# Last column unit of the second input projection, cut into four pieces that TensorE issues between the first attention heads

## The chip, the core and the metric

One NeuronCore of one Trainium2 chip runs the kernel; no other core takes part. The metric is the device time of one execution in microseconds (us), the median over runs. The inputs lie in HBM, the one output goes back there, and one launch does everything.

## What is computed

The reference chains two transformer-like blocks over one sequence of 256 tokens with 1024 features, in float32. The change touches only the mixer of the second block, layer 0. It normalises the rows, multiplies by an input projection, splits the result into queries, keys, values, an output gate, forget logits and a pooling input, runs eight heads of "forgetting" attention and a causal pooling at four widths, and multiplies both by an output projection:

```
def _fox_pool_mixer(h, w_in, f_bias, q_gain, k_gain, pool_w, pool_scale, w_out):
    proj = h @ w_in
    q, k, v, og, f_logit, u = jnp.split(proj, SPLITS, axis=-1)
    q, k = rmsnorm per head of q, k;  log_f = log_sigmoid(f_logit + f_bias);  cum = cumsum(log_f)
    attn = forgetting_attention(q, k, v, cum) * sigmoid(og)
    pool = _multiscale_causal_pool(u, pool_w, pool_scale)
    return jnp.concatenate([attn, pool], axis=-1) @ w_out
```

(The lines on q, k, log_f and cum are condensed.) The head logits are `q @ k.T * scale + cum[query] - cum[key]`, masked to earlier tokens, and go through a softmax.

## The kernel before, in words

The program is written out by hand for each engine: the order of the statements in an engine's function is the order in which the engine works, and semaphores tie the engines together. Nothing schedules the instructions anew.

**Projections in three matmuls.** Weights are streamed from HBM by the SP queue as tiles of 128x2048 float32 into a ring of six slots (`ring`). ScalarE (ACT) rounds each tile to the fast matmul type (`round_tile`, L1733 to L1739, into `high`, `twin_r` or `arena_r`), VectorE (DVE) subtracts to get the remainder (`rest_of_tile`, L2370 to L2374, into `ring_lo`), and TensorE (PE) makes three matmuls of 128x512 per chunk: high by high, high by rest, low by high (`three`, L838 to L844). A column unit of 512 columns is two tiles and, with two blocks of 128 tokens and four chunks per tile, 48 matmuls (`product_tok`, L846). The input projection `hy_in` has five such units: q, k, v, og and, last, the pooling input u. Unit u works on tiles 2u and 2u+1, and its results are `hy_in` 2u and 2u+1, one for each block of tokens. `hy_out` is the output projection with two units.

**Accumulator banks.** PSUM has eight banks, `ps[:, b, :]`. Every result of a stage is numbered, and its bank follows from a running count over all stages modulo 8 (`bank`, L357). `claim` (L371) makes TensorE wait until the bank's previous result was read, `filled` announces a result, `full` waits for it.

**Attention.** For head h TensorE makes `logits(h)` (L1396 to L1406, four matmuls: L1402 and L1403 add the cumulated forget gates from triangular matrices `fgate`, L1404 and L1405 add q by k). VectorE masks them and takes the row maximum (`row_max`, L2920 to L2929), ScalarE takes two exponentials (L2112, L2114), TensorE transposes the three blocks of weights (`turn_weights`, L1408; the transposes are L931), ScalarE copies them out (`turned_weights`, L2106), TensorE multiplies them by v (`attended`, L1417), and VectorE divides and gates (`attend`, L2931 to L2939). TensorE's order is logits 0, logits 1, transposes 0, and then for each h: logits h+2, attended h, transposes h+1. After head 6 come the four pooling products, which read u, and beside head 7 their mixing products (L901); then `attT` transposes the attended values, ScalarE and VectorE make their high and low parts (L2129, L2951, L2955), and `hy_out` begins.

**The order around the change.** TensorE: units 0 to 3 of `hy_in`, the transposes of q and k (`qkT`, 16 at L931), unit 4, then the heads, whose first logits wait for all 24 pieces of `fgate` and for the copies of `qkT`. VectorE, after q and k are scaled (`qk_ready`, L2910): the rest of `hy_in` tile 8, the 24 multiplications that make `fgate` (L2914 to L2916), the rests of `hy_in` tile 9 and of `hy_out` tiles 0 and 1, two memsets, and then the heads. ScalarE: the scaled copies of the results `hy_in` 0 to 7 (L2097), the table for Exp (L1805), four copies of `qkT` (L1721), the rounding of `hy_out` 0 and 1, the copies of `hy_in` 8 and 9, and then the heads.

Of the kernel before, what the change touches and what calls it, by code (L numbers as in the profile page):

```python
# [26 lines left out]
ACT = mybir.ActivationFunctionType  # L27
# [44 lines left out]
               ("ada2", 8), ("gate2a", 2), ("h2T", 4), ("router", 3), ("gate2b", 2), ("moe", 0), ("a0T", 4), ("f", 3), ("hy_in", 10), ("qkT", 4),  # L72
               ("att", 24), ("pool", 4), ("mix", 4), ("attT", 2), ("hy_out", 4), ("f0T", 4), ("r0T", 4),
               ("rw_r", 4), ("rw_k", 4), ("rw_v", 4), ("lw", 1), ("la", 1), ("lg", 2), ("w2", 4), ("a2", 4),
               ("g2", 4), ("L", 4), ("PC", 1), ("artT", 8), ("bT", 4), ("kT", 4), ("rk", 117),
               ("yoT", 4), ("rw_o", 4), ("f1T", 4)]

# [212 lines left out]
def build(nc, a, out, dbg=None):  # L290

    with ExitStack() as ctx:
# [63 lines left out]

        def bank(stage, i):  # L357
            if stage == "moe":
                return BANKS - MOE_BANKS + i % MOE_BANKS
            return (UNITS[stage] + i) % BANKS  # L360

        def use(stage, i):
            if stage == "moe":
                return units_in_bank(UNITS["moe"], bank(stage, i)) + i // MOE_BANKS
            moe = len(MOE) // MOE_BANKS if UNITS[stage] >= UNITS["moe"] and bank(stage, i) >= BANKS - MOE_BANKS else 0
            return (UNITS[stage] + i) // BANKS + moe
# [34 lines left out]

        def units_in_bank(n, b):

            return (n - b + BANKS - 1) // BANKS

# [417 lines left out]
        def _(pe):  # L823
# [138 lines left out]
            def experts(stage):  # L962
# [62 lines left out]
                def banks_read(banks=range(BANKS)):  # L1025
                    units = UNITS[TURNED.get(stage, "moe")]
                    for b in banks:
                        moe = len(MOE) // MOE_BANKS if stage != "moe" and b >= BANKS - MOE_BANKS else 0
                        pe.wait_ge(sem(f"ps_read{b}"), units_in_bank(units, b) + moe)
# [355 lines left out]
            for u in range(5):  # L1385
# [10 lines left out]
            def logits(h):  # L1396
# [3 lines left out]
                claim(pe, "att", 3 * h)  # L1400
                q_h, k_h = qT[base:base + HD, pair, :], kTm[base:base + HD, pair, :]
# [22 lines left out]
            pe.wait_ge(sem("fgate"), 24)  # L1424
            all_read(pe, "qkT", 4)
            logits(0)
            logits(1)
            turn_weights(0)
            for h in range(FOX_H):
                if h + 2 < FOX_H:  # L1430
                    logits(h + 2)
                if h == FOX_H - 1:
# [278 lines left out]
        def _(act):  # L1711
# [367 lines left out]
            for i in range(10):  # L2079
# [10 lines left out]
                if i == 8:  # L2090
                    act.wait_ge(sem(f"w_used{slot('hy_in', 7)}"), (TILES["hy_in"] + 7) // SLOTS + 1)
                    round_tile("hy_out", 0)
# [1304 lines left out]
```

## Time and profile before

| | |
|---|---|
| median of 3 runs | 1840.51 us (1840.09 to 1841.83) |
| the profiled execution: its time | 1838.22 us |
| its span | 1836.2 us |
| PE busy | 1716.7 us, 93% |
| DVE busy | 916.9 us, 50% |
| ACT busy | 667.4 us, 36% |
| granted TensorE clock, mean | 0.973 |

The span is counted from the first to the last record of the profile, and every start time below is in microseconds from its beginning. The execution's own time is 2.0 us longer than its span. The mixer's stretch that the change touches lies between 1090 and 1150 us. A granted clock of 1.00 is TensorE's upper level (2.4 GHz) and 0.50 the lower one (1.2 GHz).

### The profile page before, as it was taken

What the parts mean: (1) busy time and instruction counts of PE and PEld (TensorE: products, weight loads), DVE (VectorE), ACT (ScalarE), POOL (GpSimd) and SP (SyncE); (2) the same over time, 40 slices, a digit from 0 to 9 for tenths busy, and PEclk for the clock granted to TensorE, in tenths of its full rate; (3) what the DMA queues carried; (4) which work ended last, traced back from release to release, by engine and by line L of the source; (5) the groups of instructions that cost most, each with busy time, mean ns of one, the idle gap of its engine ahead of it and who ended that gap; (6) DMA issues with size and microseconds to landing.
All of it is one profiled execution on the core that took longest, in us unless ns stands there. A gap on an engine that the chain in (4) does not pass through costs nothing.

```text
span 1836.2 us, 31524 instructions
## 1 busy us (share of the span) xinstructions
PE 1716.7 (93%) x12778; PEld 1242.2 (68%) x12778; DVE 916.9 (50%) x1356; ACT 667.4 (36%) x950; POOL 292.8 (16%) x152
## 2 busy tenths in 40 slices
PE   6999999999889999999999798899989979989998
PEld 3899998788444444444444486788867659968887
DVE  4276842756832121122112685655458685675443
ACT  3445446542401121121112374444444253244432
POOL 1378877300010000000000000000000003300000
PEclk8999999999979999999999899899999989989999
DMA  9555552055798999999989651445544400025542
GB/s 373 184 184 184 184 184 92 30 227 203 289 424 329 420 412 423 407 366 424 423 348 425 268 183 46 178 168 198 206 174 158 149 1 27 4 92 183 202 169 86
DMA packets 52902, 414.52 MB, mean 226 GB/s; under 512 B 8501, under 2 KB 8533, under 8 KB 12449
## 3 DMA queue, kind: packets, MB, share of 16 engines
q1 hardware_dynamic: 44768, 391.14, 54.5%
q0 software_dynamic: 7584, 19.86, 2.9%
q8 instruction: 95, 1.56, 0.4%
q10 hardware_dynamic: 416, 1.66, 0.2%
q14 instruction: 39, 0.31, 0.0%
HBM read 549.99 MB, written 2.10 MB: 301 GB/s over the span
## 4 chain that ended last, share of the span: by engine, by line
PE 83%; DVE 9%; ACT 3%; issue 2%; DMA 1%; POOL 0%; DVEq 0%; ACTq 0%; SPq 0%; POOLq 0%
PE ps L1146 14%; PE ps L842 10%; PE ps L843 10%; PE ps L844 10%; PE ps L1165 7%; PE ps L883 5%; PE ps L885 5%; PE ps L884 5%; PE ps L1179 3%; PE ps L1551 3%; PE ps L901 3%; PE ps L1132 2%; DVE ring_lo L2374 1%; PE ps L1587 1%; PE ps L931 1%
## 5 line engine op out<-in xcount | busy, mean ns | idle before, releaser
L843 PE MATMUL ps<-ring_lo,arena_r 128*128 128x512 f32 x888 | 350.0, 394 | 0.0
L1146 PE MATMUL ps<-arena 128*32 128x512 f32 (+1 forms) x880 | 234.2, 595 | 1.3 <-issue 1.3
L885 PE MATMUL ps<-arena_r,ring_lo 128*128 128x256 f32 x768 | 217.3, 283 | 0.0
L842 PE MATMUL ps<-arena_r 128*128 128x512 f32 x528 | 210.3, 398 | 2.1 <-DVE arena_r L2400 2.1
L844 PE MATMUL ps<-arena_r 128*128 128x512 f32 x528 | 206.7, 392 | 0.0
L1146 PE MATMUL ps<-ring,arena 128*32 128x512 f32 (+1 forms) x704 | 204.8, 594 | 0.9 <-issue 0.5
L843 PEld LDWEIGHTS ps<-ring_lo,arena_r 128*128 128x128 f32 x888 | 169.5, 191 | 34.1 <-issue 0.5
L2374 DVE TENSOR_TENSOR ring_lo<-ring,arena_r 128x2048 fp32r<-128x2048 f32 x66 | 150.7, 2291 | 76.7 <-ACT arena_r L1738 76.7
L2824 DVE SCALAR_TENSOR_TENSOR arena<-ps,arena 128x256 f32<-128x256 f32 x36 | 17.4, 484 | 296.8 <-ACT arena L1876 296.8
L1738 ACT ACTIVATE high<-ring 128x2048 fp32r<-128x2048 f32 x62 | 118.5, 1915 | 117.5 <-PE ps L883 71.7
L883 PE MATMUL ps<-arena_r,high 128*128 128x256 f32 x528 | 150.9, 286 | 2.4 <-DVE ring_lo L2374 1.3
L884 PE MATMUL ps<-arena_r,high 128*128 128x256 f32 x528 | 149.4, 283 | 0.0
L885 PEld LDWEIGHTS ps<-arena_r,ring_lo 128*128 128x128 f32 x768 | 147.3, 192 | 0.0
L1738 ACT ACTIVATE arena_r<-ring 128x2048 fp32r<-128x2048 f32 x66 | 126.0, 1920 | 40.7 <-DMA ring<-in_weights 40.7
L715 POOL TENSOR_TENSOR ring_lo<-ring,high 128x2048 fp32r<-128x2048 f32 x26 | 120.5, 4634 | 86.6 <-ACT high L1738 86.6
L1146 PE MATMUL ps<-spare,arena 128*32 128x512 f32 (+1 forms) x336 | 119.9, 593 | 3.8 <-issue 3.8
L1165 PE MATMUL ps<-arena 128*32 128x512 f32 (+1 forms) x440 | 119.4, 593 | 1.8 <-issue 1.8
L766 POOL DMA_INDIRECT arena<-h_rows,arena x36 | 35.9, 998 | 496.9 <-PE ps L1132 396.0
L842 PEld LDWEIGHTS ps<-arena_r 128*128 128x128 f32 x528 | 99.6, 189 | 22.1 <-issue 2.8
L844 PEld LDWEIGHTS ps<-arena_r 128*128 128x128 f32 x528 | 99.5, 189 | 21.0
L1165 PE MATMUL ps<-ring,arena 128*32 128x512 f32 (+1 forms) x352 | 104.9, 593 | 2.5 <-issue 2.1
L883 PEld LDWEIGHTS ps<-arena_r,high 128*128 128x128 f32 x528 | 101.3, 192 | 5.8 <-issue 2.2
(490 smaller groups left out, 3307.7 us busy)
## 6 DMA issues: line engine op xcount, KB each, us to landing
ring<-in_weights SPq DMA_DIRECT2D x183, 1024.0 KB, 4.8
arena<-in_moe_gu SPq DMA_DIRECT2D x53, 2048.0 KB
ring<-in_moe_gu SPq DMA_DIRECT2D x34, 2048.0 KB
arena<-in_moe_dn SPq DMA_DIRECT2D x53, 1024.0 KB
ring<-in_moe_dn SPq DMA_DIRECT2D x34, 1024.0 KB
spare<-in_moe_gu SPq DMA_DIRECT2D x17, 2048.0 KB
twin<-in_moe_dn SPq DMA_DIRECT2D x17, 1024.0 KB
arena<-in_ln POOLq DMA_DIRECT2D x2, 1024.0 KB, 7.5
```

The costliest lines, as they stand in the source:

```text
L715: pool.tensor_tensor(ring_lo[:, s, :], ring[:, s, :], hi_of(stage, i).bitcast(F32), ALU.subtract).then_inc(sem(f"w_split{s}"), 1)
L842: head = pe.matmul(dst, hi, w, start=start, stop=False, skip_group_check=True)
L843: pe.matmul(dst, hi, rest, start=False, stop=False, skip_group_check=True)
L844: return head, pe.matmul(dst, lo, w, start=False, stop=stop, skip_group_check=True)
L883: head = pe.matmul(dst, w, hi[:, k, :], start=(k == 0), stop=False)
L884: pe.matmul(dst, w, lo[:, k, :], start=False, stop=False)
L885: mm = pe.matmul(dst, rest, hi[:, k, :], start=False, stop=(k == count - 1))
L901: mm = pe.matmul(dst, lhs, rhs, start=(n == 0), stop=(n == len(pairs) - 1))
L1146: mm = pe.matmul(pb("moe", mu("gu", i))[at, :], x_cols[:, k, at], gu_w[s % SETS][:, k * 512:(k + 1) * 512], start=(k == 0), stop=(k == KC ...
L1165: mm = pe.matmul(pb("moe", mu("y", i, n))[at, :], hid_cols[:, i % 2, f, at], dn_w[s % SETS][:, f * D + n * 512:f * D + n * 512 + 512], sta ...
L1738: fn(hi_of(stage, i), ring[:, s, :], ACT.Copy).then_inc(sem(f"w_hi{s}"), 1)
L2374: tt(ring_lo[:, s, :], ring[:, s, :], hi_of(stage, i).bitcast(F32), S).then_inc(sem(f"w_split{s}"), 1)
```

## The change

The last unit of `hy_in` leaves its place before the heads. `pooled_input(n)` issues it in four pieces of 12 matmuls: pieces 0 and 1 take tile 8 for the first and second block of tokens, pieces 2 and 3 take tile 9. Piece 0 comes after logits 1, pieces 1, 2 and 3 after logits 2, 3 and 4. The 24 multiplications for `fgate` are spread over VectorE's heads, three at a time, and each `logits(h)` waits for its own three. VectorE's rests of `hy_in` 8 and 9 and of `hy_out` 0 and 1 stand between head work; ScalarE rounds `hy_out` 1 within head 3, and copies out `hy_in` 8 and 9 within head 4. For the banks, the two results of `hy_in` that stay open hold two banks, the results of the heads go round the other six, and a table gives each unit its bank; the results after the heads keep the banks that they had.

```
+def attention_units():
+
+    order = [("hy_in", 8, 0), ("hy_in", 9, 1)]
+    order += [("att", i, 2 + i % 6) for i in range(24)]
+    order += [("pool", g, g) for g in range(4)]
+    order += [("mix", g, g) for g in range(4)]
+    return order + [("attT", 0, 4), ("attT", 1, 5)]
...
-            for u in range(5):
+            for u in range(4):
                 product_tok("hy_in", (hT_hi, hT_lo), 2 * u, 2 * u)
...
+                pe.wait_ge(sem("fgate"), 3 * h + 3)
...
-            pe.wait_ge(sem("fgate"), 24)
+            def pooled_input(n):
+
+                half, t = n // 2, n % 2
+                if half == 0:
+                    claim(pe, "hy_in", 8 + t)
+                if t == 0:
+                    split("hy_in", 8 + half)
+                for k in range(4 * half, 4 * half + 4):
+                    head, mm = three(pb("hy_in", 8 + t), (hT_hi[:, k, tokens(t)], hT_lo[:, k, tokens(t)]), "hy_in",
+                                     8 + half, slice((k % 4) * 512, (k % 4 + 1) * 512), k == 0, k == KC - 1)
+                    if k == 4 * half:
+                        carry(head)
+                if half:
+                    filled(mm, "hy_in", 8 + t)
+                if n == 1:
+                    used(mm, "hy_in", 8)
+                if n == 3:
+                    used_late("hy_in", 9)
+
             all_read(pe, "qkT", 4)
             logits(0)
             logits(1)
+            pooled_input(0)
             turn_weights(0)
             for h in range(FOX_H):
                 if h + 2 < FOX_H:
                     logits(h + 2)
+                if h < 3:
+                    pooled_input(h + 1)
...
-            for i in range(10):
+            for i in range(8):
...
-                if i == 8:
-                    act.wait_ge(sem(f"w_used{slot('hy_in', 7)}"), (TILES["hy_in"] + 7) // SLOTS + 1)
-                    round_tile("hy_out", 0)
-                    act.wait_ge(sem(f"w_used{slot('hy_in', 8)}"), (TILES["hy_in"] + 8) // SLOTS + 1)
-                    round_tile("hy_out", 1)
...
+                scaled_projection(i)
+            warm(ACT.Exp)
+            copy_units("qkT", 4, lambda i: buf(10)[:, i * 512:(i + 1) * 512])
+            act.wait_ge(sem(f"w_used{slot('hy_in', 7)}"), (TILES["hy_in"] + 7) // SLOTS + 1)
+            round_tile("hy_out", 0)
...
+                if h == 3:
+                    act.wait_ge(sem(f"w_used{slot('hy_in', 8)}"), (TILES["hy_in"] + 8) // SLOTS + 1)
+                    round_tile("hy_out", 1)
+                if h == 4:
+                    scaled_projection(8)
+                    scaled_projection(9)
...
+            gate_triangles(0)
+            gate_triangles(1)
+            rest_of_tile("hy_in", 8)
             row_max(0)
+            gate_triangles(2)
             row_max(1)
+            gate_triangles(3)
+            rest_of_tile("hy_in", 9)
             for h in range(FOX_H):
+                if h + 4 < FOX_H:
+                    gate_triangles(h + 4)
                 if h + 2 < FOX_H:
                     row_max(h + 2)
                 attend(h)
+                if h in (1, 5):
+                    rest_of_tile("hy_out", h // 4)
```

**TensorE, from the last transpose of q and k on.** Before (the first matmuls of unit 4 follow at once; a `[waits ...]` names the semaphores that an instruction waits for):

```order
L931 MATMUL ps<-cst,arena 128x128 [waits ps_read2]
L931 MATMUL ps<-cst,arena 128x128 x3
L842 MATMUL ps<-twin_r,arena_r 128x512 [waits w_split5,ps_read6,ps_read5]
L843 MATMUL ps<-ring_lo,arena_r 128x512
L844 MATMUL ps<-twin_r,arena_r 128x512
```

Now, at the same place (L959 is the transpose, L1429 the first matmul of `logits`, L870 the first of `three`):

```order
L959 MATMUL ps<-cst,arena 128x128 [waits ps_read0]
L959 MATMUL ps<-cst,arena 128x128 x3
L1429 MATMUL ps<-arena,cst 128x384 [waits ps_read0,ps_read3,ps_read7,fgate,ps_read6,ps_read5]
L1430 MATMUL ps<-arena,cst 128x128
L1431 MATMUL ps<-arena 128x128
L1432 MATMUL ps<-arena 128x256
L1429 MATMUL ps<-arena,cst 128x384 [waits fgate,ps_read6]
L1430 MATMUL ps<-arena,cst 128x128
L1431 MATMUL ps<-arena 128x128
L1432 MATMUL ps<-arena 128x256
L870 MATMUL ps<-twin_r,arena_r 128x512 [waits w_split5,ps_read1]
L871 MATMUL ps<-ring_lo,arena_r 128x512
```

The logits of heads 0 and 1 have moved ahead of the unit's first piece, and directly behind the transposes of q and k; `ps_read5`, `6`, `7` and `0` are ScalarE's four copies of those transposes.

**VectorE, from `qk_ready` on, as it is now** (L2968 to L2970 make a head's `fgate`, L2429 a tile's rest, L2978 to L2981 are a head's row maximum). Before, the rest of tile 8, all 24 multiplications, three more rests and the two memsets stood ahead of the first L2978:

```order
L2994 MEMSET arena 128x128 [waits dve_order]
L2968 TENSOR_SCALAR arena<-cst,small 128x128 [waits dve_order]
L2969 TENSOR_SCALAR arena<-cst,small 128x128 [waits fgate]
L2970 TENSOR_SCALAR arena<-cst,small 128x128 [waits fgate]
L2968 TENSOR_SCALAR arena<-cst,small 128x128 [waits fgate]
L2969 TENSOR_SCALAR arena<-cst,small 128x128 [waits fgate]
L2970 TENSOR_SCALAR arena<-cst,small 128x128 [waits fgate]
L2429 TENSOR_TENSOR ring_lo<-ring,twin_r 128x2048 [waits w_hi5,fgate]
L2978 COPY arena<-ps 128x128 [waits ps_full3]
```

The gates of two heads and one rest remain ahead of head 0; the others have moved behind it.

**TensorE, end of the heads and start of `hy_out`.** Before (the last rows but one are the transposes `attT`, the last row is the first matmul of `hy_out`):

```order
L931 MATMUL ps<-cst,arena 128x128 [waits ps_read3,ps_read2]
L931 MATMUL ps<-cst,arena 128x128 x3
L931 MATMUL ps<-cst,arena 128x128 [waits ps_read4]
L931 MATMUL ps<-cst,arena 128x128 x3
L842 MATMUL ps<-high,arena_r 128x512 [waits lo_catT,w_split1,ps_read6,ps_read5]
```

Now:

```order
L959 MATMUL ps<-cst,arena 128x128 [waits ps_read5,ps_read0]
L959 MATMUL ps<-cst,arena 128x128 x3
L959 MATMUL ps<-cst,arena 128x128 [waits ps_read6]
L959 MATMUL ps<-cst,arena 128x128 x3
L870 MATMUL ps<-high,arena_r 128x512 [waits lo_catT,w_split1,ps_read6,ps_read5]
```

A transpose claims its bank, so `attT` lay in banks 3 and 4 and lies in banks 5 and 6 now, and the first results of `hy_out` go to banks 5 and 6 in both. There the last reader was ScalarE's copy of a pooling result before, and is VectorE's subtraction from `attT` (L2955) now.

## Rows read from the trace of the kernel before

**Rows 1.** The page, chain that ended last: shares of the span by engine

```profile
PE 83%; DVE 9%; ACT 3%; issue 2%; DMA 1%; POOL 0%; DVEq 0%; ACTq 0%; SPq 0%; POOLq 0%
```

**Rows 2.** Timeline of PE: start us, us, engine, line, operation, count [idle before <-releaser]

```profile
1094.34 1.91 PE L931 MATMUL ps<-cst,arena 128*128 128x128 f32 x16
1096.01 0.48 PE L842 MATMUL ps<-twin_r,arena_r 128*128 128x512 f32 x1
...
1102.38 0.50 PE L842 MATMUL ps<-high,arena_r 128*128 128x512 f32 x1 [0.66 <-DVE ring_lo L2374]
```

**Rows 3.** Timeline of PE, from the first logits to the end of head 5

```profile
1107.97 0.81 PE L1402 MATMUL ps<-arena,cst 128*128 128x384 f32 x2
...
1109.77 0.91 PE L1402 MATMUL ps<-arena,cst 128*128 128x384 f32 x2
...
1112.90 0.55 PE L931 MATMUL ps<-cst,arena 128*128 128x128 f32 x3 [1.14 <-ACT arena L2114]
...
1115.33 0.88 PE L1417 MATMUL ps<-arena 128*128 128x64 f32 x6 [0.17 <-ACT arena L2106]
1116.05 0.50 PE L931 MATMUL ps<-cst,arena 128*128 128x128 f32 x3
1116.38 0.81 PE L1402 MATMUL ps<-arena,cst 128*128 128x384 f32 x2
...
1122.88 0.81 PE L1402 MATMUL ps<-arena,cst 128*128 128x384 f32 x2
...
1134.80 1.44 PE L1417 MATMUL ps<-arena 128*128 128x64 f32 x6 [1.90 <-ACT arena L2106]
```

**Rows 4.** Waits of PE, 1096 to 1149: who for whom, us in total, times, longest

```profile
PE ps L1417 <- ACT arena L2106: 3.7, 7, 1.9
```

**Rows 5.** Timeline of ACT, around the copies of the transposed q and k

```profile
1094.62 0.69 ACT L2097 ACTIVATE arena<-ps,small 128x512 f32<-128x512 f32 x1 [0.78 <-PE ps L844]
1095.33 1.28 ACT L1805 ACT_TABLE_LOAD   x1
...
1096.86 2.49 ACT L1721 ACTIVATE arena<-ps 128x512 f32<-128x512 f32 x4
```

**Rows 6.** Timeline of DVE, from the first piece of `fgate` to head 0

```profile
1092.31 0.28 DVE L2914 TENSOR_SCALAR arena<-cst,small 128x128 f32<-128x128 f32 x1
...
1100.03 4.49 DVE L2374 TENSOR_TENSOR ring_lo<-ring,high 128x2048 fp32r<-128x2048 f32 x2
...
1109.95 0.29 DVE L2926 COPY arena<-ps 128x128 f32<-128x128 f32 x1 [2.83 <-PE ps L1405]
...
1111.45 0.17 DVE L2929 TENSOR_SCALAR small<-small 128x2 f32<-128x2 f32 x1
```

**Rows 7.** Timeline of ACT, head 1: exponentials and copy of head 0's weights

```profile
1113.63 0.40 ACT L2112 ACTIVATE arena<-arena,small 128x128 f32<-128x128 f32 x1 [0.79 <-DVE small L2929]
...
1114.79 0.49 ACT L2106 ACTIVATE arena<-ps 128x384 f32<-128x384 f32 x1
```

**Rows 8.** Timeline of DVE, end of the heads

```profile
1147.16 1.23 DVE L2951 TENSOR_TENSOR arena_r<-arena,arena_r 128x1024 fp32r<-128x1024 f32 x1 [2.52 <-ACT arena_r L2126]
1148.42 1.42 DVE L2955 TENSOR_TENSOR arena_r<-ps,arena_r 128x512 fp32r<-128x512 f32 x2
```

**Rows 9.** Timeline of PE, start of `hy_out`

```profile
1148.64 0.77 PE L842 MATMUL ps<-high,arena_r 128*128 128x512 f32 x1 [2.37 <-DVE arena_r L2951]
```

**Rows 10.** Busy time of PE by stretches: us, PE busy, PEclk (granted clock), DMA share, GB/s

```profile
1134.80:1138.20 3.40, 3.40 (x11) 0.52 0.00 0
...
1148.60:1152.00 3.40, 3.36 (x8) 0.50 0.00 0
1152.00:1172.20 20.20, 20.20 (x89) 1.00 0.46 157
1172.20:1174.50 2.30, 0.03 (x1) 1.00 0.00 0
...
1175.90:1182.60 6.70, 5.60 (x17) 0.50 1.00 418
```

More of the change, by code:

```diff
@@ L76 @@
                ("yoT", 4), ("rw_o", 4), ("f1T", 4)]
+def attention_units():
[4 more added lines that the diff above has]
+    return order + [("attT", 0, 4), ("attT", 1, 5)]
+MIXED_UNITS = {"heads": attention_units()}
 def starts(stages):
@@ L354, in build, with place_units, place @@
         ident, le, gt, ones = const("ident"), const("le"), const("gt"), const("ones")
+        bank_of, use_of, used_before = {}, {}, {}
+        def place_units():
+            uses, at = [0] * BANKS, 0
+            def place(stage, i, b):
+                bank_of[stage, i], use_of[stage, i] = b, uses[b]
+                uses[b] += 1
+            for stage, count in UNIT_STAGES:
+                used_before[stage] = list(uses)
+                if stage == "moe":
+                    for i in range(len(MOE)):
+                        place(stage, i, BANKS - MOE_BANKS + i % MOE_BANKS)
+                elif stage in MIXED_UNITS:
+                    for name, i, b in MIXED_UNITS[stage]:
+                        place(name, i, (at + b) % BANKS)
+                    at += len(MIXED_UNITS[stage])
+                else:
+                    for i in range(count):
+                        place(stage, i, at % BANKS)
+                        at += 1
+        place_units()
         def bank(stage, i):
-            if stage == "moe":
-                return BANKS - MOE_BANKS + i % MOE_BANKS
-            return (UNITS[stage] + i) % BANKS
+            return bank_of[stage, i]
         def use(stage, i):
[L363 to L366, printed above, removed]
+            return use_of[stage, i]
         def pb(stage, i):
@@ L400, in all_read @@
                 was_read(eng, stage, i)
-        def units_in_bank(n, b):
-            return (n - b + BANKS - 1) // BANKS
         def slot(stage, i):
@@ L1025, in banks_read @@
                 def banks_read(banks=range(BANKS)):
-                    units = UNITS[TURNED.get(stage, "moe")]
                     for b in banks:
-                        moe = len(MOE) // MOE_BANKS if stage != "moe" and b >= BANKS - MOE_BANKS else 0
-                        pe.wait_ge(sem(f"ps_read{b}"), units_in_bank(units, b) + moe)
+                        pe.wait_ge(sem(f"ps_read{b}"), used_before[TURNED.get(stage, "moe")][b])
                 if stage != "moe":
@@ L2078, in _, with scaled_projection @@
             hy = [q_tok, k_tok, v_tok, og, u_tok]
-            for i in range(10):
+            def scaled_projection(i):
+                act.wait_ge(sem("hy_scale"), i % 2 + 1)
+                full(act, "hy_in", i)
+                step.read(fn(hy[i // 2][:, i % 2, :], pb("hy_in", i), ACT.Sigmoid if i // 2 == 3 else ACT.Copy,
+                             scale=sml("hs", 1, i % 2)), "hy_in", i)
+            for i in range(8):
                 if i == 2:
@@ L2910, in _, with gate_triangles @@
             step(tt(qk[:, 16:32, :], qk[:, 16:32, :], rows(rows2[:, FOX_H + HD:FOX_H + 2 * HD], 16), M), "qk_ready")
-            rest_of_tile("hy_in", 8)
-            for h in range(FOX_H):
+            def gate_triangles(h):
                 lf0, lf1 = lf[:, h:h + 1], lf[:, FOX_H + h:FOX_H + h + 1]
```

11 lines of the change are left out of this document (removed), and 2 rows, old and new, of the table UNIT_STAGES.

## The prediction, made before the changed kernel ran

> **What bounds the kernel now.** I read the chain of waits first. TensorE holds 83% of the chain that ended last [rows 1], so time is won or lost where TensorE stops. I then read the timelines of the stretch that the change touches, engine by engine, and last the granted clock there.
>
> In TensorE's timeline the transposes of q and k start at 1094.34, and unit 4 starts at 1096.01 without a pause; its second tile begins at 1102.38 after a stop of 0.66 us, for which VectorE's rest of tile 9 was late [rows 2]. The first logits start at 1107.97 [rows 3]. While unit 4 ran, two long jobs were hidden under it. ScalarE loaded the table for Exp and made its four copies of the transposed q and k, until 1096.86 + 2.49 = 1099.35 [rows 5]. VectorE made the 24 pieces of fgate from 1092.31 to 1100.03, 0.32 us each [rows 6].
>
> In the heads TensorE is nearly full. It stops 1.14 us before the first transposed weights, and seven times, 3.7 us in all, for ScalarE's copy of the weights; 1.90 us of that is the last one, at 1134.80 [rows 3, 4]. Two heads take 1122.88 - 1116.38 = 6.50 us [rows 3]. Behind the heads TensorE stops 2.37 us until the first part of the output projection's input is ready [rows 9]. So between 1096.01 and the last stop before head 6 there are 0.66 + 1.14 + 1.8 = 3.6 us of stops that pieces of a product could fill, and 1.90 us behind them.
>
> **The change part by part.** The sum is made against the profiled execution: 1838.22 us, of which 1836.2 are its span. The median of the three runs is 1840.51, 2.3 us above it.
>
> *Logits directly behind the transposes.* TensorE finishes the transposes at 1096.01, and the first logits need ScalarE's four copies, which nothing in the change makes earlier: ScalarE still copies result 7 at 1094.62, loads the table, and ends at 1099.35 [rows 2, 5]. What covered this wait, unit 4, is gone. TensorE stands still for 3.3 us. The gates of heads 0 and 1 are not late: `qk_ready` lies one rest of a tile before 1092.31, near 1090.1, and 6 x 0.32 behind the memsets ends before 1093 [rows 6].
>
> *TensorE's work from there.* After 1099.35 I expect no stop until the logits of head 5 are done, so I add up occupations, each the distance between starts. Logits take 1109.77 - 1107.97 = 1.80, `attended` 0.72, three transposes 0.33 [rows 3]. The second tile of unit 4 took 1107.97 - 1102.38 = 5.59 for 24 matmuls [rows 2, 3], so a piece of 12 is 2.8. Six logits 10.8, four pieces 11.2, three `attended` 2.2 and four sets of transposes 1.3 make 25.5. The logits of head 5 end at 1124.85; before it was 1122.88 + 1.80 = 1124.68. The term is **+0.2**: what the pieces fill is what the new stop costs. Each piece also puts two more changes of matmul type in the queue; the first matmul behind one took 0.48 to 0.50 us [rows 2], about 0.1 more than the others, and I keep 0 to 0.5 for four pieces in the range.
>
> *Does VectorE keep up?* Work that stood ahead of the heads stands among them: six of the eight triples of fgate, at 0.97 us, and four rests of tiles, at 4.49 / 2 = 2.25 us [rows 6]. A head's maximum takes 1111.62 - 1109.95 = 1.7 us [rows 6]. The tight place is head 4: `attend(1)`, the rest of `hy_out` 0 and a triple, 4.0 us in all, stand between `attended(1)` and that maximum, which starts some 2 us after its logits are done. From there the maximum, the exponentials and the copy take 1.7 + 1.2 + 0.5 = 3.4 [rows 6, 7], while TensorE has piece 3, head 2, a set of transposes and the logits of head 5, 2.8 + 0.7 + 0.3 + 1.8 = 5.6. The two come out even: cost 0, with up to 1 us in the range. After head 5's logits the order is the old one, at the old 6.50 us per two heads, and the stop before `attended(6)` stays. ScalarE's rounding of `hy_out` 1 and its two copies (2 x 0.69 [rows 5]) wait for pieces 1 and 3, done by then, and fall where it waits for VectorE. The two ring slots of the unit are released 9 to 16 us later; their next tiles belong to the stage behind `hy_out`, whose own 20 us [rows 10] are a cover, and a tile lands in 4.8 us by the page: cost 0. The SP queue holds nothing else that is urgent, and POOL has no work here.
>
> *The clock.* TensorE's three stops of about 2 us here and right behind were each followed by the lower level. After the 1.90 us at 1134.80 the granted clock was 0.52 over 3.4 us; after the 2.37 us it was 0.50 from 1148.60 to 1152.00, and full from then on; after the 2.3 us from 1172.20 (and some work) it was 0.50 for 6.7 us [rows 3, 9, 10]. The 1.14 us before head 0 had no such end. The new stop is 3.3 us, longer than the three that lost the clock. A stretch of 3.4 us at half speed does the work of 1.7, and the logits and pieces behind it are work without a stop, so I take **+1.7**. The ends are 0 (as behind 1.14 us) and +3.4 (as behind 1172). This cost is not in the profile of before at this place.
>
> *The banks.* The rows of TensorE's order show `hy_out` waiting for banks 5 and 6, and `attT` now lies in them. Before, the first matmul had to wait only for `lo_catT`, VectorE's subtraction ending at 1148.39, and it started at 1148.64. Now it waits for L2955 too, 1148.42 + 1.42 = 1149.84 [rows 8, 9]. Its second tile needed L2955 in any case, but the first did not. The start moves to 1149.9 or 1150.1, by 1.2 to 1.45: **+1.3**. Nothing hides it, since TensorE runs through the whole output projection (1152.00:1172.20, busy 20.20 [rows 10]).
>
> The sum is 0.2 + 1.7 + 1.3 = **+3.2 us**: 1841.4 for the execution profiled, 1843.7 as a median.
>
> The trace puts the stops that can be filled at 3.6 us, and the new stop at 3.3. The Trainium skill, Perfetto Trace Analysis, section Optimization Strategy, says that a kernel whose busiest engine changes over time may gain from interleaving the regimes. By it alone the time would fall by the 3.6 us of stops; it says nothing of the cover that is taken away, and by the rows that nearly balances it. The same page, section Matmuls, asks that independent groups rotate through different PSUM banks; that speaks against the bank that `attT` now shares with `hy_out`, and row and rule lead to the same +1.3.
>
> **The rivals.**
>
> *A, the forecast:* stop, half clock and bank, +3.2. Alone it runs from +2.3 to +4.5.
>
> *B, slower by more than 0.2%:* the lower clock lasts twice as long. The place is the start of `hy_out`. The stop there grows from 2.37 to about 3.6 us, and behind the stop at 1172.20 the lower level held for 6.7 us instead of 3.4 [rows 10]. If it outlasts the first 3.4 us here, or behind the transposes, it costs another 1.7: +4.9, 1845.4. Against it: behind both earlier stops, followed by unbroken matmuls, it held 3.4.
>
> *C, the clock holds at the new stop:* +0.2 + 1.3 = +1.5, 1842.0. For it: work of 1.9 us right before the stop and continuous matmuls after it. Against it: three shorter stops lost the clock.
>
> *D, the change earns its stops:* TensorE gets through the transposes' copies without standing, or the stops are filled at no price, and the time falls by up to 3.6 us, to 1836.9. This is what the rule on interleaving says. Against it are rows 5: the last copy ends at 1099.35 and `logits(0)` reads it. For a gain the bank's 1.3 would have to be hidden too.
>
> *E, VectorE becomes the bound of the heads:* each head from 3 to 5 waits on its maximum. By the tight place above it costs up to 1 us a head, +3 at most, on top of C: +4.5.
>
> **How the numbers follow.** 0.2% is 3.7 us, about what a measurement of this kernel can tell from no change. Chances: A 0.50, B 0.18, C 0.18, D 0.07, E 0.07. A lies within 3.7 us in two thirds of its own spread. Slower by over 0.2% is then 0.17 + 0.18 + 0.06 of the others, about 0.40; faster by over 0.2% needs more than all stops, 0.03; within it is 0.57. The time is A's, 1843.7. The range leaves out most of D and the ends of B and E: from C with its clock kept and 1 us of scatter (the three runs spread over 1.7 us), 1840.8, to B with the same, 1846.5.
>
> **What would show it.** In the changed profile, TensorE should stop about 3.3 us before the first logits, released by ScalarE's copies; the granted clock should read about 0.50 for 3.4 us behind it; head 5's logits should end near 1126.5; the stop before `attended(6)` should still be there, about 2 us; and the first matmul of `hy_out` should be released by L2955's successor and start near 1151.8, against 1148.64. The forecast is wrong if the logits start before 1099, if the clock stays full, or if the output projection starts before 1150.

## The result, and the profile after

| | before | changed |
|---|---|---|
| median of 17 runs each | 1840.2 us (1837.77 to 1846.05) | 1843.56 us (1842.03 to 1848.08) |
| ratio, 95% interval | | 1.0021 [1.0014, 1.0028] |
| the profiled execution: its time, its span | 1838.22, 1836.2 us | 1842.62, 1840.6 us |
| granted TensorE clock, mean | 0.973 | 0.975 |

The changed kernel is slower by 0.21%, some 3.4 us by the medians. TensorE's share of the chain that ended last rose from 83% [rows 1] to 85%:

```profile
PE 1717.1 (93%) x12778; PEld 1243.4 (68%) x12778; DVE 917.4 (50%) x1356; ACT 667.7 (36%) x950; POOL 293.1 (16%) x152
...
PE 85%; DVE 8%; ACT 2%; issue 2%; DMA 1%; POOL 0%; DVEq 0%; ACTq 0%; SPq 0%; POOLq 0%
```

The timeline of TensorE in the changed kernel, from the transposes of q and k to the output projection (L959 transposes, L1429 starts a head's logits, L870 starts a product, L1444 is `attended`, L929 the mixing products; the number in brackets is the stop before the row; the rows at 1129.28 and 1131.09 are head 5's logits and head 3's `attended`):

```profile
1095.32 1.91 PE L959 MATMUL ps<-cst,arena 128*128 128x128 f32 x16
1100.68 0.88 PE L1429 MATMUL ps<-arena,cst 128*128 128x384 f32 x2 [3.46 <-ACT arena L1769]
...
1129.28 0.81 PE L1429 MATMUL ps<-arena,cst 128*128 128x384 f32 x2
...
1131.09 0.88 PE L1444 MATMUL ps<-arena 128*128 128x64 f32 x6
...
1134.71 0.88 PE L1444 MATMUL ps<-arena 128*128 128x64 f32 x6 [0.69 <-ACT arena L2155]
...
1141.20 0.88 PE L1444 MATMUL ps<-arena 128*128 128x64 f32 x6 [2.06 <-ACT arena L2155]
...
1150.00 0.65 PE L929 MATMUL ps<-arena 128*128 128x256 f32 x2
1151.13 1.09 PE L959 MATMUL ps<-cst,arena 128*128 128x128 f32 x8 [0.48 <-DVE arena L2989]
1155.19 0.47 PE L870 MATMUL ps<-high,arena_r 128*128 128x512 f32 x1 [2.97 <-DVE arena_r L3017]
```

Three things are to be seen against rows 2, 3 and 9. The first logits are preceded by a stop of 3.46 us that ScalarE's copies (L1769) end. The stop before head 6's `attended` is still there, 2.06 us against 1.90. And the stop before `hy_out` is 2.97 us instead of 2.37, with a later releaser: L3017, the second subtraction behind `attT`. The first subtraction, which was the releaser of before [rows 8, 9], ends at 1152.41 + 1.23 = 1153.64, some 1.5 us before `hy_out` starts, in VectorE's timeline:

```profile
1152.41 1.23 DVE L3013 TENSOR_TENSOR arena_r<-arena,arena_r 128x1024 fp32r<-128x1024 f32 x1 [1.34 <-ACT arena_r L2181]
1153.68 1.42 DVE L3017 TENSOR_TENSOR arena_r<-ps,arena_r 128x512 fp32r<-128x512 f32 x2
```

TensorE's busy time and granted clock by stretches (start:end, length, busy time, clock, DMA share, GB/s) tell the rest:

```profile
1097.20:1100.68 3.48, 0.03 (x2) 1.00 0.64 266
1101.50:1111.80 10.30, 10.30 (x27) 0.51 0.00 0
1142.50:1145.90 3.40, 3.40 (x10) 0.53 0.00 0
1156.20:1159.50 3.30, 3.30 (x10) 0.52 0.00 0
1182.50:1189.20 6.70, 4.99 (x25) 1.00 1.00 415
```

Behind the new stop the clock fell to its lower level and stayed there for 10.3 us. The 3.4 us at half clock behind the next two long stops are those of before [rows 10]. The last row is a stretch that before ran at 0.50 for 6.7 us, behind a stop of the same 2.29 us; here it ran at 1.00.

**The difference, added up.** I take the stretch from the first transpose of q and k to the first matmul of `hy_out`, and with half of its low-clock time taken off for what it would be at full clock. That last is approximate, since part of the low clock can fall into a stop.

| | whole | at the lower clock | without half of that |
|---|---|---|---|
| before, 1094.34 to 1148.64 | 54.30 | 3.4 | 52.6 |
| changed, 1095.32 to 1155.19 | 59.87 | 10.3 + 3.4 | 53.0 |

The stretch is 5.57 us longer: 5.15 of clock and some 0.4 of work and stops. It began 0.98 later, upstream of any edit, and the span as a whole is 4.4 longer; so 1840.6 - 1836.2 - 5.57 - 0.98 = -2.15 us came back behind it. That is about what the stretch at 1182.50 saves by keeping the full clock. Before, TensorE worked 5.60 us at 0.50 there [rows 10], half of which is 2.8; the next stop for VectorE grew by 0.63, from the first row to the second, which leaves 2.2:

```profile
1178.97 0.77 PE L842 MATMUL ps<-arena_r 128*128 128x512 f32 x1 [1.01 <-DVE arena_r L2400]
```
```profile
1185.30 0.47 PE L870 MATMUL ps<-arena_r 128*128 128x512 f32 x1 [1.64 <-DVE arena_r L2455]
```

### The profile page after: what moved, and what is told of

Read it like the earlier page. It is cut to its first block, busy times and chain, and to the rows that moved or that the text cites. A ratio compares the mean times of both kernels' runs of the same rounds, so it can differ in the third digit from the quotient of the medians.

```text
span 1840.6 us, 31530 instructions
## 1 busy us (share of the span) xinstructions
PE 1717.1 (93%) x12778; PEld 1243.4 (68%) x12778; DVE 917.4 (50%) x1356; ACT 667.7 (36%) x950; POOL 293.1 (16%) x152
## 4 chain that ended last, share of the span: by engine, by line
PE 85%; DVE 8%; ACT 2%; issue 2%; DMA 1%; POOL 0%; DVEq 0%; ACTq 0%; SPq 0%; POOLq 0%
PE ps L1172 14%; PE ps L870 11%; PE ps L872 11%; PE ps L871 11%; PE ps L1191 7%; PE ps L911 5%; PE ps L913 5%; PE ps L912 5%; PE ps L1205 3%; PE ps L1599 3%; PE ps L929 2%; PE ps L1158 2%; PE ps L1635 1%; DVE ring_lo L2429 1%; PE ps L959 1%
## 5 line engine op out<-in xcount | busy, mean ns | idle before, releaser
L870 PE MATMUL ps<-arena_r 128*128 128x512 f32 x528 | 209.4, 397 | 3.3 <-DVE arena_r L2455 3.3
L2429 DVE TENSOR_TENSOR ring_lo<-ring,arena_r 128x2048 fp32r<-128x2048 f32 x66 | 150.7, 2291 | 75.1 <-ACT arena_r L1786 75.0
L870 PEld LDWEIGHTS ps<-arena_r 128*128 128x128 f32 x528 | 99.1, 188 | 22.9 <-issue 3.7
L1172 PEld LDWEIGHTS ps<-arena 128*32 128x32 f32 (+1 forms) x880 | 66.1, 118 | 58.0 <-issue 58.0
```

Source lines behind the costliest of these rows:

```text
L870: head = pe.matmul(dst, hi, w, start=start, stop=False, skip_group_check=True)
L1172: mm = pe.matmul(pb("moe", mu("gu", i))[at, :], x_cols[:, k, at], gu_w[s % SETS][:, k * 512:(k + 1) * 512], start=(k == 0), stop=(k == KC ...
L2429: tt(ring_lo[:, s, :], ring[:, s, :], hi_of(stage, i).bitcast(F32), S).then_inc(sem(f"w_split{s}"), 1)
```

## The experiments

Each kernel is compared with the kernel before, run beside it on the same chip; medians stand beside the ratio and its 95% interval, and the ratio is not simply the quotient of two medians. The kernel before had medians of 1840.15 us beside the runs whose names begin with a, 1841.03 beside b and 1840.04 beside c. "Stretch" is the one defined above, read like the two columns behind it from one profile of each kernel. "Rest" is the span less the start of the first transposes behind `hy_out`; its clock is the level behind those transposes (0.50 for 6.8 us, or 1.00).

| kernel | median | ratio to before | stretch | of it at low clock | rest, its clock |
|---|---|---|---|---|---|
| before | see above | 1 | 54.30 | 3.4 | 661.6, 0.50 |
| changed | 1843.56 | 1.0021 [1.0014, 1.0028] | 59.87 | 13.7 | 659.5, 1.00 |
| a1_banks_apart | 1841.9 | 1.0008 [0.9995, 1.0021] | 58.52 | 13.6 | 658.8, 1.00 |
| a2_filler | 1841.1 | 1.0003 [0.9994, 1.0012] | 56.39 | 6.8 | 658.6, 1.00 |
| a3_piece_first | 1841.68 | 1.0002 [0.9992, 1.0013] | 56.82 | 6.8 | 659.0, 1.00 |
| a4_banks_only | 1839.89 | 0.9997 [0.9987, 1.0006] | 54.44 | 3.4 | 661.0, 0.50 |
| b1_all_repairs | 1836.01 | 0.9971 [0.9960, 0.9981] | 51.87 | 6.8 | 661.4, 0.50 |
| b2_pieces_and_rests | 1838.3 | 0.9982 [0.9971, 0.9994] | 53.04 | 3.4 | 659.1, 1.00 |
| b3_piece_behind_stop | 1844.46 | 1.0015 [1.0004, 1.0027] | 59.26 | 10.2 | 659.6, 1.00 |
| b4_copies_first | 1841.25 | 1.0007 [0.9996, 1.0018] | 53.59 | 3.4 | 658.6, 1.00 |
| c1_banks_spread | 1835.92 | 0.9981 [0.9973, 0.9990] | 54.79 | 6.8 | 658.8, 1.00 |
| c2_changed_again | 1844.25 | 1.0029 [1.0017, 1.0040] | 59.85 | 13.7 | 659.0, 1.00 |
| c3_stop_alone | 1843.59 | 1.0020 [1.0011, 1.0029] | 59.99 | 10.2 | 659.5, 1.00 |

The last column matters for every ratio. The rest took 661.0 to 661.6 us in the three profiles that fell to the lower level behind the same stop of 2.29 us, and 658.6 to 659.6 in the ten that didn't. No kernel was edited there, and why the clock held in some is open. How often the kernel before falls there in its other executions isn't known either, so 2 to 3 us of a gain or loss in the medians can come from this place and not from the stretch.

### The stop alone, and the changed kernel again

c3 is the kernel before with one wait added ahead of the last unit; c2 is the changed kernel, unchanged, run beside the same kernel before. (The recorded expectations count the units from one: their unit 5 is unit 4 of this text.)

```
             for u in range(5):
+                if u == 4:
+                    all_read(pe, "qkT", 4)
                 product_tok("hy_in", (hT_hi, hT_lo), 2 * u, 2 * u)
```

> The kernel before with one wait more: TensorE waits for ScalarE's four copies of the transposed q and k before unit 5 of the input projection instead of behind it. Order, banks and everything else are untouched; it is the new stop alone, where unit 5 covered it. Theory: the stop is 3.3 us, the stop of 0.66 us before the second tile goes, so 2.7 us, and 1.7 us more when the lower clock follows: 3 to 4.5 us above the kernel before. Rival (TensorE's time at this place is not on the path, since the 24 pieces of fgate end only at 1100): less than 1 us.

> The changed kernel once more, for a second profile and more rounds. Theory: 3.4 us above the kernel before, a stop of 3.5 us before the first logits, and behind it a lower clock that lasts 3.4 or 10.3 us, whichever it is in this execution; the stretch from the first transpose to the output projection is 53 us plus half of what the clock is low there. Rival (the clock at the stop was an accident of one profile): the granted clock stays at 1.00 behind the stop.

c3 measured 1.0020 [1.0011, 1.0029]: +3.5 us by the medians, as much as the whole change cost. Its stop is 3.40 us, and behind it the clock was low for 3.4 us (TensorE's timeline and a stretch):

```profile
1103.85 0.47 PE L842 MATMUL ps<-twin_r,arena_r 128*128 128x512 f32 x1 [3.40 <-ACT arena L1723]
```
```profile
1104.80:1108.20 3.40, 3.40 (x10) 0.56 0.00 0
```

c2 repeated the changed kernel's profile closely, the long low clock among it:

```profile
1100.73 0.88 PE L1429 MATMUL ps<-arena,cst 128*128 128x384 f32 x2 [3.45 <-ACT arena L1769]
```
```profile
1101.50:1111.80 10.30, 10.30 (x26) 0.51 0.00 0
```

Its stretch is 5.7 us longer than before and its rest 2.2 us shorter, which makes the same 3.5. So the loss of the cover suffices for a loss of the measured size. It is not shown that it is the same loss part by part: c3 keeps the stops in the heads, and its low clock was split, 3.4 us behind the stop and 6.8 around `attended(6)`, where the changed kernel had 10.3 and 3.4.

### What the stop costs: filled, shortened, or followed by other work

a2 fills the stop with 13 matmuls of 128x512 whose result is overwritten; it is work added, of 3.2 us, and nothing else.

```
+            claim(pe, "hy_in", 9)
+            split("hy_in", 8)
+            for n in range(13):
+                pe.matmul(pb("hy_in", 9), hT_hi[:, n % 4, tokens(0)], hi_of("hy_in", 8)[:, (n % 4) * 512:(n % 4 + 1) * 512],
+                          start=True, stop=True, skip_group_check=True)
             all_read(pe, "qkT", 4)
```

> The changed kernel with 13 more matmuls of 128x512 (3.0 us at the full clock) between the transposes of q and k and the first logits; they write to a bank whose contents are overwritten later. Nothing starts earlier for them, they only keep TensorE at work in the new stop. Theory: the granted clock stays at 1.00 behind it, and the time falls by the clock's term, 1.7 us if the lower level lasts 3.4 us without them, up to 5 us if it lasts 10 us as in the one profile of the changed kernel; the stop left is 0.4 to 0.6 us. Rival (the heads are bound by VectorE, so a slower TensorE cost nothing): no change, or a loss up to 0.5 us.

```profile
1102.39 3.22 PE L1473 MATMUL ps<-twin_r,arena_r 128*128 128x512 f32 x13
...
1106.09 0.89 PE L1429 MATMUL ps<-arena,cst 128*128 128x384 f32 x2 [0.48 <-ACT arena L1774]
```
```profile
1105.60:1116.00 10.40, 9.92 (x45) 1.00 0.00 0
```

Useless work in the stop made the kernel faster by 2.5 us by the medians (the two ratios differ by 0.0018, their intervals lie apart). The first logits start 5.36 us behind the first transpose in both, so what it took away is what follows the stop: the clock read 1.00 there. The stretch fell by 3.5 us, 59.87 to 56.39, and not by the whole 5.1 of clock, since the low level around `attended(6)` lasted 6.8 us here and 3.4 in the changed kernel.

b4 shortens the stop: ScalarE copies `qkT` first and loads the table for Exp afterwards.

```
-            warm(ACT.Exp)
             copy_units("qkT", 4, lambda i: buf(10)[:, i * 512:(i + 1) * 512])
+            warm(ACT.Exp)
```

> The changed kernel with ScalarE's table load for Exp moved behind its four copies of the transposed q and k. Theory: the copies follow the transposes at 0.6 us each and end 1.3 to 1.7 us earlier; the stop before the first logits falls from 3.5 to about 2 us. The time falls by 1.5 us, and by up to 5 more if the clock then holds. Rival (the stop is not what the changed kernel pays for): no change.

```profile
1104.10 0.88 PE L1429 MATMUL ps<-arena,cst 128*128 128x384 f32 x2 [1.94 <-ACT arena L1769]
```
```profile
1104.10:1107.50 3.40, 3.40 (x15) 1.00 0.13 55
```

The stop fell from 3.46 to 1.94 and the clock held behind it. The stretch is 6.3 us shorter in its profile; by the medians the kernel is only 2.3 us faster than the changed one, and the interval of its ratio still overlaps that of the changed kernel. Its profile doesn't stand for its median: from the first transpose to the end it is 3.7 us shorter than the kernel before, and the median is 0.2 us longer. So the shorter stop is shown, and what it is worth in time is not.

b3 puts piece 0, fast matmuls of 512 columns, between the stop and the first logits.

```
             all_read(pe, "qkT", 4)
+            pooled_input(0)
             logits(0)
             logits(1)
-            pooled_input(0)
```

> The changed kernel with piece 0 behind the stop but ahead of logits 0 and 1: stop and amount of work unchanged, only the kind of work right behind the stop is another (fast matmuls with 512 columns in place of the logits). Theory (the lower clock follows from the stop alone): it lasts 3.4 to 10 us as before, and the time stays within 1 us of the changed kernel. Rival (the float32 logits behind the stop keep the clock low, as in the profile of the changed kernel, where it lasted 10.3 us): the lower clock ends after 3.4 us and the time falls by 2 to 3.5 us.

```profile
1103.25 0.47 PE L870 MATMUL ps<-twin_r,arena_r 128*128 128x512 f32 x1 [3.45 <-ACT arena L1769]
...
1112.48 0.55 PE L959 MATMUL ps<-cst,arena 128*128 128x128 f32 x3 [1.01 <-ACT arena L2163]
```
```profile
1103.20:1106.60 3.40, 3.35 (x9) 0.60 0.00 0
1106.60:1140.00 33.40, 30.98 (x161) 0.99 0.18 64
```

With the same stop and other work behind it the low clock lasted 3.4 us, not 10.3. The time did not fall (1844.46): a stop of 1.01 us came back before the first transposed weights, which piece 0 had covered, and around `attended(6)` the clock later fell for 6.8 us in this profile. The length of the low level was thus as the rival in the expectation had it, and the time was not.

### The banks

a1 is the changed kernel with `attT` in banks of the table that `hy_out` needs later; a4 is the kernel before with the changed kernel's table and nothing else; c1 is a4 with a1's edit.

```
-    return order + [("attT", 0, 4), ("attT", 1, 5)]
+    return order + [("attT", 0, 6), ("attT", 1, 7)]
```

> The changed kernel with one edit: the transposed attended values (attT) lie in the two banks that the second unit of the output projection claims, not in those of its first. Theory (new stop, clock and bank): the first matmul of the output projection is released by lo_catT again, about 2.4 us behind the last transpose instead of 3.0 to 3.6, and the time is 1.2 to 1.45 us below the changed kernel's, so 1.8 to 2.2 us above the kernel before. Rival (VectorE bounds the heads, the bank costs nothing since VectorE's two subtractions are needed 5 us later anyway): no change, 3.4 us above the kernel before.

> The kernel before with the changed kernel's table of banks and nothing else: unit 5 of the input projection stays whole and ahead of the heads, on every engine. Theory: the output projection starts 1.2 to 1.45 us later, released by VectorE's second subtraction, and the time is 1.3 us above the kernel before. Rival (six banks instead of eight for the heads make TensorE wait for a bank in each head): a loss of more than 2 us, with new waits before logits or attended. Second rival (the bank is hidden): no change.

> The kernel before with the changed kernel's table of banks, but attT in the banks of the output projection's second unit. Theory (the table does two things at the end of the heads: it costs 1.3 us at the first matmul of the output projection, and it frees the fourth mixing product from its wait for attend 7, 0.96 to 1.05 us in the kernel before, which is why the table alone measured no change): the stretch from the first transpose of q and k to the output projection falls from 54.3 to 53.1 us, and the time is 1.2 us below the kernel before. Rival (the bank of attT costs nothing at all): no change.

TensorE's timeline of a1: the stop before `hy_out` is 1.67 us and the first subtraction ends it, 1.30 us less than in the changed kernel.

```profile
1158.36 0.47 PE L870 MATMUL ps<-high,arena_r 128*128 128x512 f32 x1 [1.67 <-DVE arena_r L3013]
```

a4 did not cost those 1.3 us. Its timeline, and under it the row of the kernel before that answers to its first:

```profile
1145.78 0.65 PE L930 MATMUL ps<-arena 128*128 128x256 f32 x2
1146.90 1.09 PE L960 MATMUL ps<-cst,arena 128*128 128x128 f32 x8 [0.48 <-DVE arena L2964]
1150.97 0.76 PE L871 MATMUL ps<-high,arena_r 128*128 128x512 f32 x1 [2.97 <-DVE arena_r L2982]
```
```profile
1144.70 0.70 PE L901 MATMUL ps<-arena 128*128 128x256 f32 x2 [0.96 <-DVE arena L2937]
```

The same table that ties `hy_out` to the second subtraction frees the last mixing product, which before stood 0.96 us for `attend(7)` to read a bank. The first matmul of `hy_out` follows that product after 3.94 us before (1144.70 to 1148.64) and 5.19 in a4 (1145.78 to 1150.97), 1.25 more; the stretches differ by only 0.14 us, so 1.1 came back ahead of it. The loss of 1.3 us that was expected of the table did not come: alone it shows no difference.

c1 keeps the gain and drops the price: 0.9981 [0.9973, 0.9990], some 3.5 us where 1.2 was expected, and the clock behind the stop held:

```profile
1149.01 0.47 PE L871 MATMUL ps<-high,arena_r 128*128 128x512 f32 x1 [1.67 <-DVE arena_r L2978]
```
```profile
1149.00:1152.40 3.40, 3.39 (x15) 1.00 0.02 5
```

What the held clock gives back can be read without a correction, because no instruction between the start of `hy_out` and the next stage's transposes differs. These transposes start, in before and in c1, at:

```profile
1174.52 1.09 PE L947 MATMUL ps<-cst,arena 128*128 128x128 f32 x8 [2.29 <-ACT arena L1788]
```
```profile
1173.35 1.09 PE L976 MATMUL ps<-cst,arena 128*128 128x128 f32 x8 [2.29 <-ACT arena L1815]
```

That is 25.88 us behind the start of `hy_out` before and 24.34 in c1. The changed kernel and a4, with a stop of 2.97, have 25.91 and 25.89; a1, with 1.67, has 24.30. The full clock is worth 1.55 us, and with the stop's own 1.3 the spread of the banks is worth 2.85 in the profiles. The ratios fit but don't prove that size: c1 against a4 is 0.0016, 2.9 us, and a1 against the changed kernel 0.0013, 2.4 us, the first little more than its uncertainty and the second inside it. The profiles of c1 and a4 also differ by 2.2 us in the rest, whose clock held in c1 alone.

The stretch of c1, moreover, is not 1.2 us shorter than before, as expected, but 0.5 longer. Up to `attT` c1 and a4 issue the same instructions, and yet the low level around `attended(6)` went on for a second 3.4 us in c1 (first row) and not in a4 (second row):

```profile
1138.10:1141.50 3.40, 3.40 (x9) 0.50 0.00 0
```
```profile
1140.70:1144.10 3.40, 2.99 (x16) 1.00 0.00 0
```

Without half of the low clock the stretches are 51.4 us in c1 and 52.6 before, and the forecast 1.2 is there. But most of c1's gain on the kernel before, in its profile, is clock: 1.5 us behind the start of `hy_out` and 2.8 in the rest.

### The pieces one place earlier, and what holds them back

a3 issues each piece one head earlier, piece 0 in the stop.

```
+            pooled_input(0)
             all_read(pe, "qkT", 4)
             logits(0)
             logits(1)
-            pooled_input(0)
+            pooled_input(1)
...
-                if h < 3:
-                    pooled_input(h + 1)
+                if h < 2:
+                    pooled_input(h + 2)
```

> The changed kernel with every piece one place earlier: piece 0 right behind the transposes of q and k, ahead of logits 0, pieces 1, 2 and 3 behind logits 1, 2 and 3. Theory: piece 0 covers 2.8 us of the stop of 3.4 us, the clock stays full, and TensorE's work ends 2.8 us earlier at head 5's logits: 2.8 + 1.7 = 4.5 us below the changed kernel, or up to 6 or 7 if the lower level usually lasts longer; 1 to 2 us below the kernel before, with the bank's 1.3 us still in it. Rival (VectorE bounds the heads): at most 1 us of it arrives, since the rest of tile 9 and the maxima of heads 2 and 3 are then late, and TensorE waits in the heads instead.

Of the new stop 0.70 us is left, and the kernel is about even with before, 1.0002 [0.9992, 1.0013]: 1.9 us below the changed kernel by the medians, where 4.5 were expected. Its timelines of TensorE and of VectorE show what is late next:

```profile
1111.64 0.50 PE L870 MATMUL ps<-high,arena_r 128*128 128x512 f32 x1 [0.81 <-DVE ring_lo L2430]
...
1128.41 0.88 PE L1444 MATMUL ps<-arena 128*128 128x64 f32 x6 [2.60 <-ACT arena L2156]
```
```profile
1121.83 2.29 DVE L2430 TENSOR_TENSOR ring_lo<-ring,high 128x2048 fp32r<-128x2048 f32 x1
...
1125.00 0.29 DVE L2979 COPY arena<-ps 128x128 f32<-128x128 f32 x1
```

The rest of `hy_out` 0, 2.29 us that nobody needs for 30 us, stands on VectorE ahead of a triple and head 4's maximum. ScalarE takes head 4's exponentials before it copies head 3's weights, and so TensorE stands 2.60 us before `attended(3)`. b2 therefore makes the rest of `hy_in` 9 directly behind that of 8, and the two rests of `hy_out` after head 6:

```
             rest_of_tile("hy_in", 8)
-            row_max(0)
+            rest_of_tile("hy_in", 9)
             gate_triangles(2)
+            row_max(0)
             row_max(1)
             gate_triangles(3)
-            rest_of_tile("hy_in", 9)
...
-                if h in (1, 5):
-                    rest_of_tile("hy_out", h // 4)
+                if h == 6:
+                    rest_of_tiles("hy_out", 0, 1)
```

(ScalarE then rounds `hy_out` 1 at head 7 instead of head 3.)

> The run with every piece one place earlier, and only VectorE's and ScalarE's side work moved besides: the rest of tile 9 ahead of the maximum of head 0, the rests of hy_out 0 and 1 behind attend 6. Theory: the stop of 2.6 us before attended 3 falls below 1 us and the stop of 0.8 us before piece 2 goes, the stretch from the first transpose to the output projection shrinks from 56.8 to 53.5 us, and the time falls by 3 us against the run with the pieces alone, to 1 to 2 us below the kernel before. Rival (the stop before attended 3 comes from the chain of a head itself): less than 1 us.

TensorE's waits in b2 (what waits, for whom, us in total, times, longest): the 2.6 us are gone, and 0.7 before the first logits and the 2.3 before head 6 are left.

```profile
PE ps L1444 <- ACT arena L2156: 3.5, 3, 2.3
```
```profile
PE ps L1429 <- ACT arena L1770: 0.7, 1, 0.7
```

b2 is faster than before, 0.9982 [0.9971, 0.9994], its stretch 3.8 us shorter than a3's, of which half of 3.4 us is clock. Against the kernel before its stretch is only 1.3 us shorter; another 2.5 of its profile's gain lie in the rest, by the clock. b1 adds to b2 the two repairs from above, `attT` in other banks and the copies ahead of the table:

> The changed kernel with every piece one place earlier, attT in the banks of the output projection's second unit, ScalarE's four copies of the transposed q and k ahead of its table load, the rest of tile 9 ahead of the maximum of head 0, and the rests of hy_out 0 and 1 (and the rounding of hy_out 1) behind attend 6. Theory (three causes: lost cover with its clock, bank, and side work of VectorE in front of a head's maximum): no stop before the first logits, at most 0.9 us before attended 3, and the output projection starts 3 to 4 us earlier after the first transpose of q and k than the 54.3 us of the kernel before: 50.5 to 51.5 us. The time is 2 to 4 us below the kernel before. Rival (what TensorE saves in the heads comes back as waits for the chain maximum, exponentials, copy, 3.25 us per head): the stretch stays within 1 us of 54.3 and the time within 1 us of the kernel before.

```profile
1124.13 0.88 PE L1444 MATMUL ps<-arena 128*128 128x64 f32 x6 [0.69 <-ACT arena L2156]
...
1147.95 0.47 PE L870 MATMUL ps<-high,arena_r 128*128 128x512 f32 x1 [1.74 <-DVE arena_r L3014]
```
```profile
1094.00:1132.50 38.50, 36.53 (x195) 1.00 0.25 92
1148.00:1171.00 23.00, 21.99 (x96) 1.00 0.37 137
```

With the clock at 1.00 from the transposes to 1132.50 (then it fell for 6.8 us around `attended(6)`) its stretch is 51.87 us, just above the 50.5 to 51.5 expected, 2.4 below before and 8.0 below the changed kernel. It measured 1836.01 us, 0.9971 [0.9960, 0.9981]: 5.0 us under the kernel before, 7.5 under the changed one, and faster than both. Of the kernels that gained, it alone has a profile whose rest is at the lower level as before: 2.4 us of the profile's gain are the stretch's, and 1.5 the clock's behind the start of `hy_out`. Against c1, which has no pieces at all, its ratio is lower by 0.0010, inside the intervals: the pieces with their repairs are worth 1 to 2 us here, if anything.

## Why the prediction was right, and where its working was not

The time, 1843.7 forecast and 1843.56 measured, came out nearer than its terms; that it came so near is luck. By its own steps:

- **The stop at the logits: right.** 3.3 us forecast, 3.46 in the profile, released by the copies as said; c3 shows that this stop alone costs as much as the whole change.
- **"The term is +0.2": about right.** With half of the low-clock time off, the stretch is longer by some 0.4 us, bank term included; the pieces filled stops of about the new stop's length.
- **VectorE, cost 0: right for this order.** The tight place cost nothing that shows: no stop stands before `attended(3)`, neither here nor in a2, where the clock held, and the small ones of heads 4 and 5 are 0.69 and 0.28 us. Rival E was no fiction, though: with the pieces one place earlier (a3) the same place cost 2.60 us, and b2, which moved the rests, took it away.
- **"I take +1.7" for the clock: the sign right, the size wrong.** In two profiles of the changed kernel the lower level lasted 10.3 us behind the stop, which is 5.1, beyond the upper end of 3.4. Rival B's "twice as long" was nearer, and still short: it was three times as long, behind the transposes. Head 5's logits show it: they end at 1131.09, where 1126.5 was forecast, 4.6 later, of which 0.98 came from upstream and 3.4 is the clock's excess. Left out was also what happens later: a stretch that ran at 0.50 before [rows 10] ran at 1.00, and about 2.15 us came back.
- **"The banks: +1.3": half of it.** The first matmul of `hy_out` is released by the second subtraction, and a1 takes 1.30 us off by one line. But the step looked only at who claims a bank late, not at who is freed by the same table: the last mixing product no longer waits for `attend(7)`, worth 1.1, and a4, the table alone, has a ratio of 0.9997 [0.9987, 1.0006]. Net 0.1 to 0.2 where the sum had 1.3, and the stop is 2.97 us where some 3.6 was forecast. The start "near 1151.8" came at 1155.19, by the clock and the 0.98 from upstream.
- **The range**, 1840.8 to 1846.5, is slightly wider than its own working gives: C less 1 us is 1841.0, and B plus 1 is 1846.4.
- **Rival D** (a gain from the interleaved regimes) fell as it stands: the Trainium skill, Perfetto Trace Analysis, section Optimization Strategy, says that interleaving regimes may make a kernel faster, and this change was 0.21% slower. With the hole almost filled and VectorE's order repaired (b2) the ratio is 0.9982, but its stretch shows only 1.3 us of that. b1's 0.9971 holds the spread of the banks too, and isn't clear of c1, which has no pieces.

So the sum came out because a clock term too small by 3.4 was met by a bank term too large by 1.1 to 1.2 and by 2.15 us that came back behind the stretch: 3.2 + 3.4 - 1.1 - 2.15 = 3.35, and with the 0.98 from upstream about the 4.4 of the two profiles.

**What stays open.** Why the clock stayed low for 10.3 us when logits and then pieces followed the stop, and for 3.4 when fast matmuls followed (b3, c3), isn't settled; there are two profiles of the one and one each of the others, and c1 and a4 show that the same instructions and nearly the same stop (1.89 and 1.90 us) can be followed by 6.8 and by 3.4. Why the rest held the clock in ten profiles of thirteen is open too. How much of the +3.4 us in the medians is clock is known only through a2, whose interval is wide. The transposes of q and k start anywhere from 1094.22 to 1100.73 in these profiles, before the first edit has any effect, so single spans can't be compared across kernels; stretches and medians were used for that reason.

## What to carry to other kernels

Before work is moved away, look at what runs underneath it: here unit 4 hid 3.4 us of ScalarE's copies, and taking the cover away (c3) cost as much as the whole change, while reordering the hidden work (rests that are needed late go behind a head's maximum) and moving the pieces into the hole made the kernel faster than before (b2), of which its own stretch shows 1.3 us. Reordering the copies ahead of a table load shortened the stop by 1.5 us (b4). When accumulator banks are reassigned, list both who now waits for a later reader and who is set free, and price a stop with the clock behind it: shortening the stop before `hy_out` by 1.3 us gave 2.85 in the profiles. And when a clock level changes far from the edit, count it apart before a gain is put down to the edit.

## What the runs showed of the chip that was not expected

- Matmuls that compute nothing needed paid for themselves: 13 of them in a stop of 3.46 us (0.48 us of it was left) kept the clock at 1.00 behind it and made the kernel 2.5 us faster by the medians.
- Stops of nearly one length ended differently. At the start of `hy_out` 1.67 and 1.74 us kept the clock (a1, c1, b1), and 2.37 and 2.97 lost it (before, changed, a4). At the logits 1.94 us kept it (b4) and 3.4 to 3.46 lost it; before `attended(6)` stops of 1.90 and 2.06 lost it. And the stop of 2.29 us behind `hy_out` was followed by 0.50 in three kernels (before, a4, b1) and by 1.00 in the changed kernel and all others, though the stop was the same.
- The low level lasted 3.4, 6.8 or 10.3 us in these stretches, while TensorE worked on: 10.30 us busy of 10.30 in the longest. The longest was behind float32 logits of 128 to 384 columns (the changed kernel, twice); behind fast 512-column matmuls and an equal stop it was 3.4 (b3, c3).
